# Expert weights through three pairs of split slots instead of four single ones, low parts 2048 columns wide, last turn and gather one block sooner

**Profile.** One profiled execution on the slowest core, in us unless ns is written; L12 is line 12 of the kernel. 1 busy time (PEld: TensorE's weight loads), 2 busy tenths in 40 slices (PEclk: granted clock), 3 DMA queues, 4 the chain that ended last, 5 costly groups with the idle time before them and its releaser, 6 DMA issues.

```text
span 1706.1 us, 28329 instructions
## 1 busy us (share of the span) xinstructions
PE 1684.7 (99%) x10168; PEld 1489.5 (87%) x10168; DVE 1445.9 (85%) x1728; ACT 1205.0 (71%) x1520; POOL 59.7 (3%) x85
## 2 busy tenths in 40 slices
PE   9999999999999999999999999999999999999997
PEld 9989999999998999988888888888888888888885
DVE  7888876565788897799999999999999999999996
ACT  5587665443557865578877877778788787778785
POOL 0230000000002000100000000000000000000000
PEclk9999999999999999999999999999999999999999
DMA  8659555545554454499999999999999999999993
GB/s 294 195 177 362 159 173 197 176 171 198 173 158 143 137 176 161 149 377 386 354 360 386 350 365 385 352 364 376 347 376 376 339 383 365 345 392 350 357 385 146
DMA packets 210701, 486.82 MB, mean 285 GB/s; under 512 B 8401, under 2 KB 12801, under 8 KB 210625
## 3 DMA queue, kind: packets, MB, share of 16 engines
q1 hardware_dynamic: 204656, 467.08, 76.4%
q0 software_dynamic: 5856, 18.60, 3.5%
q10 hardware_dynamic: 112, 0.08, 0.0%
HBM read 473.13 MB, written 12.60 MB: 285 GB/s over the span
## 4 chain that ended last, share of the span: by engine, by line
PE 97%; DVE 2%; ACT 1%; issue 0%; DVEq 0%
PE bank L1390 30%; PE bank L1391 29%; PE bank L1392 29%; PE bank L1698 1%; PE bank L1532 1%; PE bank L1563 1%; PE bank L1548 1%; PE bank L1501 1%; PE bank L1645 1%; PE bank L1725 0%; PE bank L1726 0%; PE bank L1518 0%; DVE act L892 0%; ACT act L814 0%; PE bank L1485 0%
## 5 line engine op out<-in xcount | busy, mean ns | idle before, releaser
L875 DVE TENSOR_TENSOR wlo<-raw,whi 128x1024 fp32r<-128x1024 f32 x878 | 1041.3, 1221 | 183.1 <-ACT whi L562 111.7
L722 ACT ACTIVATE whi<-raw 128x1024 fp32r<-128x1024 f32 x672 | 700.1, 1062 | 143.7 <-PE bank L1392 142.5
L1390 PE MATMUL bank<-whi,act 128*128 128x512 f32 x1344 | 530.0, 394 | 5.0 <-DVE act L892 4.9
L1392 PE MATMUL bank<-whi,act 128*128 128x512 f32 x1344 | 523.7, 390 | 0.0
L1391 PE MATMUL bank<-wlo,act 128*128 128x512 f32 x1344 | 523.5, 390 | 0.0
L1390 PEld LDWEIGHTS bank<-whi,act 128*128 128x128 f32 x1344 | 252.4, 188 | 59.2 <-issue 6.8
L1392 PEld LDWEIGHTS bank<-whi,act 128*128 128x128 f32 x1344 | 252.3, 188 | 53.2
L1391 PEld LDWEIGHTS bank<-wlo,act 128*128 128x128 f32 x1344 | 252.6, 188 | 50.4
L562 ACT ACTIVATE whi<-raw 128x1024 fp32r<-128x1024 f32 x206 | 213.2, 1055 | 94.6 <-PE bank L1392 92.7
L1390 PE MATMUL bank<-hhi,whi 128*128 128x256 f32 x896 | 258.9, 289 | 0.0
L1391 PE MATMUL bank<-hlo,whi 128*128 128x256 f32 x896 | 254.5, 284 | 0.0
(11 more groups left out here) (205 smaller groups left out, 1168.1 us busy)
## 6 DMA issues: line engine op xcount, KB each, us to landing
raw<-in_moe_w SPq DMA_DIRECT2D x336, 1024.0 KB, 6.8
raw<-in_w_in SPq DMA_DIRECT2D x50, 1024.0 KB, 5.3
raw<-in_ffn_w SPq DMA_DIRECT2D x33, 1024.0 KB, 5.2
slot_rows<-zero POOLq DMA_DIRECT2D x9, 1024.0 KB, 18.7
raw<-in_w_o SPq DMA_DIRECT2D x8, 1024.0 KB, 5.1
raw<-in_wb_w_out SPq DMA_DIRECT2D x4, 1024.0 KB, 5.3
raw<-in_na_w_out SPq DMA_DIRECT2D x4, 1024.0 KB, 5.5
raw<-in_conv_w_out SPq DMA_DIRECT2D x4, 1024.0 KB, 5.1
```

Of the source, the lines that this page charges most:

```text
L722: sc.activation(whi[:, s * PIECE:(s + 1) * PIECE], raw[:, r:r + PIECE], ACT.Copy).then_inc(hi_ready, 1)
L875: dv.tensor_tensor(wlo[:, w], raw[:, r:r + PIECE], whi[:, w].bitcast(F32), ALU.subtract).then_inc(lo_ready, 1)
L1390: pe.matmul(out, ahi, bhi, start=first, stop=False, skip_group_check=True)
L1392: return pe.matmul(out, alo, bhi, start=False, stop=last, skip_group_check=True)
```

**Old kernel.**

| | before |
|---|---|
| median of three runs | 1706.65 us |
| the profiled execution's own time, and its span | 1707.87 us, 1706.1 us |
| PE busy | 1684.7 us (99%) |
| DVE busy | 1445.9 us (85%) |
| ACT busy | 1205.0 us (71%) |
| chain that ended last | PE 97%, DVE 2%, ACT 1% |
| HBM | 285 GB/s over the span |
| 880 to 1000 us (experts): PE, DVE, ACT busy of 120 us | 119.38, 110.80, 94.94 us |
| same stretch: TensorE clock granted, HBM | 1.00, 367 GB/s |
| expert loop: first matmul of the first expert | 717.11 us |

**Task.**

```python
def moe_swiglu(h, w_router, b_router, w1, w3, w2):
    logits = (h @ w_router).astype(jnp.float32) + b_router.astype(jnp.float32)
    top_val, top_idx = lax.top_k(logits, TOP_K)
    top_w = jax.nn.softmax(top_val, axis=-1)
    gate = jnp.sum(jax.nn.one_hot(top_idx, N_EXPERTS, dtype=jnp.float32) * top_w[..., None], axis=-2)
    ...
    for e in range(N_EXPERTS):                       # 8 experts, D = 1024, D_FF_EXPERT = 3584
        out = out + gate[..., e:e + 1] * swiglu(h, w1[e], w3[e], w2[e])   # (silu(h@w1) * (h@w3)) @ w2
```

**Patch.** Inside the expert stage a pair of pieces (one chunk) takes one of three pairs of slots: the second and the first half of `whi`/`wlo`, then `hhi`/`hlo`. ScalarE still writes the high part a piece at a time and stays four pieces ahead (`AHEAD`); VectorE writes the low part of a whole chunk in one operation of 2048 columns. The first chunk is split ahead where three pieces were, the second inside the routing: on ScalarE after its last table, on VectorE between `normalised_tokens(1)` and the flag. The last product of an expert is turned after the second piece of the last block but one, the next expert's tokens are gathered after its third, and the operations of ScalarE and VectorE for them move likewise.

```diff
@@ -76,6 +76,7 @@
 EJ = D_FFE // 512
 EP = 3 * EJ * 4
 CREDIT = 8
+AHEAD = 4
 
 
 def mixer_blocks(l):
@@ -416,6 +417,20 @@
             else:
                 (act_evac if key in act_evac.order else dve_evac).wait(eng, key)
 
+        def expert_slot(q, lo=False):
+
+            pair = (1, 0, 2)[q // 2 % 3]
+            if pair == 2:
+                return (hlo if lo else hhi)[:, (q % 2) * PIECE:(q % 2 + 1) * PIECE]
+            return (wlo if lo else whi)[:, (2 * pair + q % 2) * PIECE:(2 * pair + q % 2 + 1) * PIECE]
+
+        def expert_pair(c, lo=False):
+
+            pair = (1, 0, 2)[c % 3]
+            if pair == 2:
+                return (hlo if lo else hhi)[:, :]
+            return (wlo if lo else whi)[:, pair * CHUNK:(pair + 1) * CHUNK]
+
         SCATTERS = 4 * (E + 1)
         GATHERS = 2 * (E + 1)
         OUT_BANK = (0, 2, 7, 3)
@@ -712,14 +727,13 @@
                 pv_done.wait(sc, (l, 2 * g + 1))
                 o_hi.fire(sc.activation(act[:, o:o + S], auxbank((l, f"o{g}"))[:, 0:S], ACT.Copy), (l, g))
 
-            def expert_split(b, e, q):
+            def expert_split(b, e, q, first=False):
                 n = NPIECES + b * E * EP + q
                 if n % 2 == 0:
                     sc.wait_ge(raw_loaded[n // 2 % NRAW], e * (16 * EP // 2 // NRAW) + 16 * (n // 2 // NRAW + 1))
-                sc.wait_ge(piece_used, e * EP + n - NSPL + 1)
+                sc.wait_ge(piece_used, e * EP + (n - 3 if first else n - 4 if q == 4 else n - 5))
                 r = (n // 2 % NRAW) * CHUNK + (n % 2) * PIECE
-                s = n % NSPL
-                sc.activation(whi[:, s * PIECE:(s + 1) * PIECE], raw[:, r:r + PIECE], ACT.Copy).then_inc(hi_ready, 1)
+                sc.activation(expert_slot(q), raw[:, r:r + PIECE], ACT.Copy).then_inc(hi_ready, 1)
 
             def first_tokens():
 
@@ -740,8 +754,8 @@
                     elif kind == "token0":
                         first_tokens()
                     elif kind == "ahead":
-                        for q in range(LEAD - 1):
-                            expert_split(0, 0, q)
+                        for q in range(2):
+                            expert_split(0, 0, q, True)
                     elif kind == "roots":
                         roots(key)
                     elif kind == "rb":
@@ -796,6 +810,8 @@
             sc.activation(stat[:, 42:44], stat[:, 40:42], ACT.Exp).then_inc(e_top, 1)
             sc.wait_ge(e_top, 1)
             sc.activation(stat[:, 92:93], stat[:, 42:43], ACT.Silu)
+            for q in range(2, AHEAD):
+                expert_split(0, 0, q, True)
             for n in ("silu_done", "ghi", "ehi", "selT_ready", "yhi"):
                 sc.sem_inc(m[n], CREDIT)
 
@@ -815,7 +831,7 @@
 
             def experts(b):
                 if b:
-                    for q in range(LEAD - 1):
+                    for q in range(AHEAD):
                         expert_split(b, 0, q)
                 gathered_hi(b, 0, 1)
                 with sc.Fori(0, E) as e:
@@ -826,7 +842,9 @@
                             sc.wait_ge(m["ylo"], at(1, 0, b, e))
                             sc.activation(act[:, 6400:6656], bank[7][:, 0:S], ACT.Copy)
                             sc.activation(stat[:, 90:91], bank[7][:, S:S + 1], ACT.Copy).then_inc(m["selT_ready"], 1)
-                        for q in range(4 * n + LEAD - 1, min(4 * n + 3 + LEAD, EP)):
+                        for q in range(4 * n + AHEAD, min(4 * n + 4 + AHEAD, EP)):
+                            if (w, j) == ("w2", EJ - 2) and q == EP - 2:
+                                turned_hi(b, e, EJ - 1)
                             expert_split(b, e, q)
                         if w == "w1":
                             if j >= 1:
@@ -836,10 +854,9 @@
                             o = (j % 2) * 512
                             sc.activation(qk[:, o:o + 512], bank[j % 2][:], ACT.Silu).then_inc(m["silu_done"], 1)
                         if (w, j) == ("w2", EJ - 2):
-                            turned_hi(b, e, EJ - 1)
                             gathered_hi(b, e, 2)
                     with sc.If(e < E - 1):
-                        for q in range(EP, EP + LEAD - 1):
+                        for q in range(EP, EP + AHEAD):
                             expert_split(b, e, q)
                     expert_block_done(sc, b, e, "w2", EJ - 1)
                     sc.wait_ge(m["selT_ready"], at(1, 1, b, e))
@@ -1122,10 +1139,12 @@
                     ins = dv.tensor_tensor(gain[:, 2 * l + 1:2 * l + 2], pcol("cq_g", l), pcol("ck_g", l), ALU.mult)
                 own(ins)
 
-            def expert_split(b, e, q):
-                n = NPIECES + b * E * EP + q
-                dv.wait_ge(hi_ready, e * EP + n + 1)
-                split_lo_at(n % NSPL, (n // 2 % NRAW) * CHUNK + (n % 2) * PIECE)
+            def expert_split(b, e, c):
+                n = (NPIECES + b * E * EP) // 2 + c
+                dv.wait_ge(hi_ready, e * EP + 2 * n + 2)
+                r = (n % NRAW) * CHUNK
+                dv.tensor_tensor(expert_pair(c, True), raw[:, r:r + CHUNK], expert_pair(c).bitcast(F32), ALU.subtract) \
+                  .then_inc(lo_ready, 2)
 
             def prepare_router():
 
@@ -1146,8 +1165,7 @@
                     elif kind == "token0":
                         prepare_router()
                     elif kind == "ahead":
-                        for q in range(LEAD - 1):
-                            expert_split(0, 0, q)
+                        expert_split(0, 0, 0)
                     elif kind == "fold":
                         fold(key)
                     elif kind == "scaled":
@@ -1268,6 +1286,7 @@
                 dv.sem_inc(m[n], CREDIT)
             select(0, 0, 0)
             normalised_tokens(1)
+            expert_split(0, 0, 1)
             own(dv.tensor_reduce(stat[:, 94:95], bank[5][:, 16:24], AX.X, ALU.max))
             dv.tensor_copy(stat[:, 95:96].bitcast(I32), stat[:, 94:95]).then_inc(flag_ready, 1)
             pos3 = posm.rearrange("p (t c) -> p t c", t=2)[:, :, 0:E]
@@ -1315,8 +1334,8 @@
             def experts(b):
                 if b:
                     clear_y(b)
-                    for q in range(LEAD - 1):
-                        expert_split(b, 0, q)
+                    for c in range(AHEAD // 2):
+                        expert_split(b, 0, c)
                     dv.wait_ge(m["gather_done"], at(2, 0, b, 0, GATHERS))
                     select(b, 0, 0)
                 gathered_lo(b, 0, 1)
@@ -1326,8 +1345,10 @@
                             accumulate(b, e, range(3))
                         if (w, j) == ("w1", 2):
                             accumulate(b, e, range(3, 4))
-                        for q in range(4 * n + LEAD - 1, min(4 * n + 3 + LEAD, EP)):
-                            expert_split(b, e, q)
+                        for c in range((4 * n + AHEAD) // 2, min(4 * n + 4 + AHEAD, EP) // 2):
+                            if (w, j) == ("w2", EJ - 2) and c == EP // 2 - 1:
+                                turned_lo(b, e, EJ - 1)
+                            expert_split(b, e, c)
                         if w == "w1" and j >= 1:
                             turned_lo(b, e, j - 1)
                         if (w, j) == ("w3", 2):
@@ -1341,11 +1362,10 @@
                             dv.tensor_tensor(qk[:, 1024 + o:1536 + o], qk[:, o:o + 512], bank[2 + j % 2][:], ALU.mult) \
                               .then_inc(m["mul_done"], 1)
                         if (w, j) == ("w2", EJ - 2):
-                            turned_lo(b, e, EJ - 1)
                             gathered_lo(b, e, 2)
                     with dv.If(e < E - 1):
-                        for q in range(EP, EP + LEAD - 1):
-                            expert_split(b, e, q)
+                        for c in range(EP // 2, (EP + AHEAD) // 2):
+                            expert_split(b, e, c)
                     dv.wait_ge(m["yhi"], at(1, 1, b, e))
                     dv.wait_ge(m["scatter_done"], at(4, 4, b, e, SCATTERS))
                     for i in range(2):
@@ -1394,6 +1414,9 @@
             def piece_view(p, ncol):
                 w = slice((p % NSPL) * PIECE, (p % NSPL + 1) * PIECE)
                 return [t[:, w].rearrange("p (k c) -> p k c", c=ncol) for t in (whi, wlo)]
+
+            def expert_view(q, ncol):
+                return [expert_slot(q, lo).rearrange("p (k c) -> p k c", c=ncol) for lo in (False, True)]
 
             def project(key, todo):
 
@@ -1737,9 +1760,6 @@
                 pe.wait_ge(gate_ready, 1)
                 with pe.Fori(0, E) as e:
                     for n, (w, j) in enumerate(EBLOCKS):
-                        if (w, j) == ("w2", EJ - 1):
-                            turn_up(b, e, EJ - 1)
-                            gather(b, e, 2)
                         if w == "w3" and j >= 1:
                             turn_up(b, e, j - 1)
                         if (w, j) == ("w2", 0):
@@ -1760,10 +1780,14 @@
```

(8 more changed lines are left out.)

**Predicted.** The prediction took TensorE to bound the kernel in the expert stage. Its sum was 1706.65 - 6.4 (end of an expert) + 2.3 (entry) = 1702.55 us, with a range of 1699.5 to 1706.3 us.

**After the run.** Run time went up by 0.64%.

The changed kernel takes 1717.76 us (median of four runs, 1715.89 to 1718.37), the kernel before 1706.66 us beside it. The ratio is 1.0064, with a 95% interval of 1.0046 to 1.0081.

The account below looks back on a forecast made before the run.

Parts of the forecast that it names:

- The end of an expert: At each of eight experts' ends, turning the last product earlier removes TensorE's wait for its low part: minus 6.4 us.
- The entry: In the routing before the first expert matmul, VectorE's split of the second chunk adds its whole length: plus 2.3 us.
- That buys VectorE slack, no time: In the expert stage, wider low parts save VectorE 0.15 us per pair, off the path, so no time is gained.
- The border: At the seven borders between experts, VectorE arrives about when needed, perhaps 0.3 us late as before: no term.
- The prediction's way to slower: At seven borders the whole-released pair comes 1.22 us late, 8.5 us in all, about 1711 us; chance of slower 0.08.

**Why the prediction was wrong.**

The prediction was 1702.6 us, with a range of 1699.5 to 1706.3, and the kernel took 1717.76 us. It had three terms. Two held in kind and nearly in size; the third, what the wide low parts cost, was set to zero, and it was the largest.

**The end of an expert, forecast at minus 6.4 us.** The step: turning the last product a block earlier removes TensorE's wait for its low part, 0.8 us in each of eight experts. Right. TensorE waited there for the low part of the last gated product (0.61 us idle, 1.65 us from the gather's first transpose to the next matmul); with the turn after the second piece of the block before, 0.79 us remain. With this part alone the kernel took 1699.71 us, 7.2 us less than before; with this part alone put back, the changed kernel took 1725.76 us, 8.0 us more.

**The entry, forecast at plus 2.3 us.** The step: one more split of VectorE in the routing delays the first matmul of the experts by its whole length. Right. VectorE's split of the second chunk stood in the routing chain and made it 2.20 us longer (the first matmul of the experts came 1.98 us later, as the stages ahead had ended 0.2 us sooner); with the split moved behind the gathered low part the kernel took 1716.03 us, 1.7 us less, and in the traces nothing of the earlier start was lost again inside the experts.

**"That buys VectorE slack, no time".** This step, by which wider low parts and a third pair of slots only shorten work off the path, failed, and the wide low parts are the main cause of the result. It reasoned from totals: ScalarE waited 135.0 us for TensorE and VectorE had 61.5 us of idle time, so both had time to spare and their work was off the path. The price of the wide operation was right (2.29 us forecast, 2.285 measured). But the change also made the low part a matter of whole chunks: it can begin only when the second high part is there, and nothing is released until the whole is done. With the low parts put back to one piece each, all else kept, the kernel took 1701.59 us: the width costs 16.2 us.

The delay came together in one place. After each w1 block ScalarE has to wait for the turned product, split it and make the silu; running four pieces ahead in place of three, it reached that wait 2.1 us before TensorE came, with no copy of the next chunk made. The two high parts (2.01 us) and then the wide low part (2.29 us) stood behind it, and the chunk was ready at 1270.34 us where TensorE's weight load wanted it at about 1270.02, 0.23 us ahead of its matmul. With low parts of one piece each the first was ready at 1275.65 for a weight load at 1277.41 and a matmul at 1277.64. The waits were on the third pair only because that pair holds the chunk that follows the turn, the first of a w2 block, and the one that follows the border between two experts; with its operands still in the third pair, the run with low parts of one piece had no such wait. With wide low parts kept and one high part more copied ahead of the turned product, 40 of 47 waits were gone and the kernel took 1705.50 us.

The sum from the traces, for an expert: five waits inside it at 17.09 - 16.80 = 0.29 us each, 1.45 us; at the border 0.60 - 0.23 = 0.37 us plus 0.1 us of the slow second matmul, less about 0.12 us that the border cost before, 0.35 us; less 1.65 - 0.79 = 0.86 us at the turn. That makes plus 0.94 us, against 1.06 measured; the other 0.12 us is not accounted for.

**The border.** The prediction saw the low part at the border "perhaps 0.3 us late, as before" and gave it no term; it cost 0.35 us more than before, seven times, 2.5 us. The cause is of the same kind: ScalarE waits 1.66 us for the old expert's last block, and both copies of the late chunk stand behind it. The prediction's way to slower, a chunk released only as a whole and thus late, named the right mechanism but only at the borders, at 1.22 us each, and gave it 1711 us. The borders were the smaller part: the same check of ready time against wanted time, done for the block after a turn, would have shown the miss.

The Trainium skill bears on both halves of this. Its page "VectorE: DVE Perf Modes" (section "The TRN2 errata — SBUF-src ops pay a fixed extra latency per instruction") has an fp32 `tensor_tensor` add at (N + 151)/0.96 ns, which makes, as an estimate, 1224 ns at 1024 and 2291 ns at 2048 columns. For the subtraction here the traces agree, with 1221 and 2285 ns. Its page "PSUM — Partial Sum Buffer" (section "Engine vs sequencer instructions") says that ScalarE's and VectorE's queues are strictly first in, first out. By that rule a copy whose slot is free still stands behind a wait for something else, and the traces agree. In the changed kernel the next chunk's first copy starts 1.61 us after the turn (1264.33 to 1265.94), behind 2.10 us of ScalarE's idle time; put ahead of that wait, it ran 1.17 us before the turn (1273.43 against 1274.60), so its slot had been free.

What the third pair of slots itself is worth is small. With it, low parts of one piece and the earlier turn the kernel took 1701.59 us, with the earlier turn alone 1699.71 us. In the traces the first matmul of the experts came 1.3 us later with it (718.39 against 717.11), an expert took 0.18 us less (120.99 against 121.17), and the last eight matmuls of the program, behind the experts, ran mostly at a lower granted clock (0.61 in 1690 to 1694 us, against 1.00), 1.2 us longer, which is not shown to come from the edit.

**What to carry to other kernels.**

Shares of busy time and totals of idle time say nothing of latency: when pieces are made larger or an order is changed on an in-order engine, work out for each kind of block when the piece is ready and when it is wanted, and do it first behind the longest wait of the producer. A wider operation that saves 0.15 us of its own held its first half back by about 2 us here: 0.95 us until the second input was there, and 1.07 us of longer work. And where a change has several parts, time the one on the path alone: here moving the turn by itself gives 7.2 us, and the other parts took it back and 11 us with it.

**What the runs showed of the hardware.**

What data has to be in time for is TensorE's weight load, not its matmul. In the expert loop the weight load starts 0.23 us ahead of its matmul, so a low part that was there 0.1 us after the matmul's usual start (1270.34 against 1270.25) was 0.3 us late for the weight load (1270.02). Of the weight load's delay most, but not all, reaches the matmuls. Three stops, all at a granted clock of 1.00:

| stop | weight load late by | its matmul late by | next start after | lost |
|---|---|---|---|---|
| kernel before, behind a border (1087.23) | 0.23 us | 0.01 us | 0.34 us | 0.12 us |
| changed kernel, first chunk of a w2 block (1270.40) | 0.38 us | 0.15 us | 0.33 us | 0.25 us |
| changed kernel, behind a border (1216.84) | 0.59 us | 0.37 us | 0.34 us | 0.48 us |

In each about 0.12 us of the delay is absorbed. The first stop does not move its own matmul; what it costs is seen only in the start of the next, at 0.34 us in place of 0.23, as the weights were loaded beside the first matmul and not ahead of it. Behind the switch from transposes to matmuls of 512 columns the second start comes at 0.31 to 0.32 us in both kernels (1136.11 to 1136.42 before, 1264.69 to 1265.01 after).
